# A limit of three on the gathers under way in the expert stage of a decoder block

## The diff under test

GpSimd gets one more wait ahead of each gather from the fourth on: gather j is issued once gather j-3 has landed in full (its semaphore has all 16 increments). The wait for the slot stays. The first and the third of the whole gate blocks get the same kind of wait, for gathers 29 and 30. Nothing else is changed.

```diff
--- before.py
+++ after.py
@@ -69,6 +69,7 @@
 
 TAIL = N_UNITS + N_GATHERS
 TAIL_K = KC // 2
+WINDOW = 3
 
 EIDS_AT = (0, PTOP // 2, PTOP)
 
@@ -313,6 +314,8 @@
                 if j in EIDS_AT:
                     pool.wait_ge(eid_ready, EIDS_AT.index(j) + 1)
                 pool.wait_ge(*used(n - RING))
+                if j >= WINDOW:
+                    gather_landed(pool, j - WINDOW)
                 pool.indirect_dma_start(out=unit(n)[:], out_offset=None, in_=experts,
                                         in_offset=bass.IndirectOffsetOnAxis(ap=eid[:, j:j + 1], axis=0)
                                         ).then_inc(gathered[j % RING], 16)
@@ -321,6 +324,7 @@
             for k in range(TAIL_K, KC - 1):
                 if k % 2 == 0:
                     pool.wait_ge(*used(TAIL + (k - TAIL_K) // 2 - RING))
+                    gather_landed(pool, N_GATHERS - WINDOW + (k - TAIL_K) // 2)
                 pool.dma_start(tail_block(k), gate_whole[k - TAIL_K]).then_inc(tail_loaded[k - TAIL_K], 16)
             for half, landed in enumerate((tail_loaded[-1], last_loaded)):
                 pool.dma_start(tail_block(KC - 1)[:, D // 2 * half:D // 2 * half + D // 2], gate_halves[half]
```

## The program it belongs to

```python
D_MODEL, SEQ, PEER_HEADS, PEER_NKEYS, PEER_TOPK = 1024, 256, 8, 128, 16
N_EXPERTS = PEER_NKEYS * PEER_NKEYS
...
def peer_ffn(h, w_pq, sub_keys, u_emb, v_emb):
    ...
        qry = (xb @ w_pq).reshape(t, PEER_HEADS, 2, PEER_HALF)
        sc = jnp.einsum('thpd,hpnd->thpn', qry, sub_keys, preferred_element_type=jnp.float32)
        v1, i1 = lax.top_k(sc[:, :, 0], kk)
        v2, i2 = lax.top_k(sc[:, :, 1], kk)
        ...
        top_s, pos = lax.top_k(cand, kk)
        eid = jnp.take_along_axis(cid, pos, axis=-1)
        gate = jax.nn.softmax(top_s, axis=-1)
        u = u_emb[eid]
        act = jax.nn.gelu(jnp.einsum('thkd,td->thk', u, xb, preferred_element_type=jnp.float32),
                          approximate=False)
        vv = v_emb[eid]
        return jnp.einsum('thk,thkd->td', (gate * act).astype(xb.dtype), vv)
...
        x = x + gt_f * peer_ffn(h, w_pq[layer], sub_keys[layer], u_emb[layer], v_emb[layer])
    return rmsnorm(x, norm_final_g)
```

## Baseline

| | |
|---|---|
| time, median of 3 | 288.83 us (288.47 to 289.76) |
| the profiled execution's own time | 288.56 us |
| its span (slowest core, core 3) | 286.5 us; all cores 283.4 to 286.5 us |
| busy: PE, DVE, ACT, POOL | 59%, 48%, 13%, 14% |
| read from HBM by the core | 90.86 MB, 318 GB/s over the span |
| GpSimd's DMA queue (q0, gathers and last gate blocks) | 36.00 MB |
| SyncE's DMA queue (q1, the stream) | 52.70 MB |
| issue to landing, median | gathers 33.0 us, stream 32.1 us, gate halves 37.9 us |

### One profiled run, no edit

The page is one execution under the profiler, slowest core; times in us unless marked ns, Lnnn a source line. Parts: engine busy times, 40 slices in busy tenths (PEclk is TensorE's granted clock), DMA queues, the critical chain, the costliest instruction groups (busy, mean ns, idle before and its releaser), DMA issues.

```text
span 286.5 us, 3556 instructions; the slowest of 8 cores (283.4 to 286.5 us)
## 1 busy us (share of the span) xinstructions
PE 170.1 (59%) x1423; PEld 80.3 (28%) x1423; DVE 136.4 (48%) x354; ACT 38.1 (13%) x93; POOL 40.1 (14%) x47
## 2 busy tenths in 40 slices
PE   0885295997699999997468421507433333433372
PEld 0642164444343446554143100301000000000120
DVE  3142022159980789905020940799544444445432
ACT  2430030000102201123003001221000000000020
POOL 3000000000000000000000473207752423000000
PEclk9997958899799999998759755755555555555557
DMA  6999999999999999999999999999999999999950
GB/s 150 312 328 339 335 338 328 333 340 342 332 337 343 335 340 328 343 332 345 327 343 341 335 333 325 331 334 334 334 340 333 337 329 340 331 329 331 340 190 19
DMA packets 13423, 91.21 MB, mean 318 GB/s; under 512 B 1664, under 2 KB 2064, under 8 KB 2656
## 3 DMA queue, kind: packets, MB, share of 16 engines
q1 hardware_dynamic: 7632, 52.70, 54.5%
q0 software_dynamic: 5344, 36.00, 37.4%
q10 hardware_dynamic: 432, 2.29, 2.9%
HBM read 90.86 MB, written 0.13 MB: 318 GB/s over the span
## 4 chain that ended last, share of the span: by engine, by line
DMA 47%; PE 24%; DVE 13%; another core or an unknown queue 7%; issue 4%; SPq 2%; ACT 1%; POOL 0%; DVEq 0%
DMA ring<-stream 21%; DMA ring<-gate_halves 14%; PE ps L817 13%; DMA ring<-experts,eid 12%; DVE ring L513 3%; SPq L294 2%; DVE shared L712 2%; PE ps L825 2%; PE ps L1016 1%; PE ps L1003 1%; PE ps L807 1%; PE ps L1044 1%; ACT shared L332 1%; PE ps L986 1%
## 5 line engine op out<-in xcount | busy, mean ns | idle before, releaser
L1044 PE MATMUL ps<-ring,lhs 128*32 128x256 f32 x256 | 34.7, 630 | 59.2 <-DVE lhs L703 58.9
L316 POOL DMA_INDIRECT ring<-experts,eid x32 | 34.7, 1085 | 197.9 <-DVE eid L664 157.6
L817 PE MATMUL ps<-ring,h 128*128 128x512 f32 x128 | 58.2, 611 | 0.0
L712 DVE CUSTOM_DVE_ANT_0 shared<-ring,shared 128x1024 f32<-128x1024 f32 x32 | 39.2, 1225 | 39.0 <-DMA ring<-experts,eid 38.8
L817 PEld LDWEIGHTS ps<-ring,h 128*128 128x128 f32 x128 | 24.7, 198 | 29.7 <-issue 29.6
L1044 PEld LDWEIGHTS ps<-ring,lhs 128*32 128x32 f32 x256 | 7.7, 141 | 85.6 <-issue 85.6
L513 DVE CUSTOM_DVE_ANT_0 ring<-ring,c_row 128x1024 f32<-128x1024 f32 x24 | 27.7, 1219 | 0.0
L332 ACT ACTIVATE shared<-ps 128x512 f32<-128x512 f32 (+1 forms) x16 | 7.8, 516 | 72.3 <-PE ps L825 25.1
L429 ACT ACTIVATE gelus<-dots 128x1 f32<-128x1 f32 x32 | 6.5, 203 | 79.5 <-DVE dots L712 79.5
L754 PE MATMUL ps<-ring,c_col 128*32 128x256 f32 x128 | 10.4, 457 | 9.6 <-DMA ring<-stream 9.6
L1016 PE MATMUL ps<-ring,hfT 128*32 128x256 f32 x128 | 9.9, 452 | 6.0 <-DMA ring<-stream 4.1
(11 more groups left out here) (205 smaller groups left out, 165.1 us busy)
## 6 DMA issues: line engine op xcount, KB each, us to landing
ring<-stream SPq DMA_DIRECT2D x50, 1024.0 KB, 32.1
ring<-gate_whole POOLq DMA_DIRECT2D x3, 512.0 KB, 36.9
h<-xT ACTq DMA_DIRECT2D x1, 1152.0 KB, 8.8
h<-keys_in ACTq DMA_DIRECT2D x1, 1024.0 KB, 12.0
ring<-experts,eid POOLq DMA_INDIRECT x32, 33.0
ring<-gate_halves POOLq DMA_DIRECT2D x2, 256.0 KB, 37.9
kiwi<-kiwi_in POOLq DMA_DIRECT2D x1, 288.0 KB, 10.8
tab<-tables SPq DMA_DIRECT2D x1, 192.0 KB, 30.1
```

The costliest lines, as they stand in the source:

```text
L316: pool.indirect_dma_start(out=unit(n)[:], out_offset=None, in_=experts, in_offset=bass.IndirectOffsetOnAxis(ap=eid[:, j:j + 1], axis=0)).t ...
L712: e.tensor_tensor_reduce(u_prod, unit(n)[:, 0:D], h_spread, 1.0, 0.0, ALU.mult, ALU.add, dots[:, j:j + 1]).then_inc(dot_ready, 1)
L817: last = e.matmul(ps[:, banks[c], :], h[:, k, P * c:P * c + P], block_w, start=(k == 0), stop=(k == KC - 1))
L1044: last = e.matmul(ps[quarter(dq), EXPERTS, 0:DQ], lhs[j % LHS_RING][:], unit(n)[:, first:first + DQ], start=(j == 0), stop=(j == N_GATHERS ...
```

## Measured

Change in run time: +1.2%.

With the limit of three the kernel takes 292.43 us (median of 10 runs, 292.03 to 294.03), beside 289.08 us for the kernel before on the same chip. The ratio is 1.0121, 95% interval 1.0092 to 1.0151: slower by 2.7 to 4.4 us. The profiled execution took 291.04 us, with spans of 285.3 to 289.0 us and core 7 as the slowest.

A forecast was written before the change was run, and what follows sets the result against it. The prediction took the DMA engines to bound the kernel from 200 us on. Its sum was 288.8 us + 0 us for an engine going dry; it forecast 288.9 us, range 287.3 to 292.5 us.

The forecast's parts named there:

- the term that it put at 0: Time added at the end by a DMA engine on the slowest path going dry under the limit of three: 0 us.
- What binds the stage: From 200 us on, the DMA engines, busy throughout at 335 GB/s; the 33.9 us from issue to landing is mostly queueing.
- The size of the refill: GpSimd's issue, 1.8 us, plus a start of 1.6 us: 3.4 us against 6.3 us on order, 2.9 us to spare.
- The queue of the engine that lands last does not run dry, and the term is 0: At each gather's refill, 2.9 us to spare keeps the last DMA engine supplied, adding 0 us.
- if always the same engine is last, that costs nothing: Leading DMA engines idle about 1.1 us at a gather, at no cost if the last engine never changes.
- The strongest way to a slower end: The last engine changes between gathers: a quarter of 1.1 us lost at 29 gathers, 8 us, giving 297 us; slower: 0.29.

## Review

### Why the prediction was wrong

**The main cause.** With three gathers on order the DMA engines run short of work, first in one large hole and then a little at each gather, and the stage is bound by what they move. In the means of the eight cores the rate falls from 327.8 to 290.5 GB/s at 180 to 190 us and from 333.9 to 326.0 GB/s at 200 to 270 us. With five on order, and the same waits, the kernel takes 289.14 us beside 289.17 us (ratio 1.0002, 0.9973 to 1.0031); with three the ratio is 1.0121 (1.0092 to 1.0151); with two the kernel takes 312.03 us. The forecast was 288.8 + 0 us and no difference that matters. The measured 292.43 us beside 289.08 us lies just inside its range of 287.3 to 292.5 us, but the term that it put at 0 is 3.4 us.

**What binds the stage: right.** The forecast said that the 16 DMA engines bound the end, that most of the 34 us from issue to landing was queueing, and that the bytes do not change. With five on order the time from issue to landing fell to 15.1 us at no measurable cost, so the long queue was worth nothing beyond that depth.

**The size of the refill: too small.** The refill is what passes from a landing until the engines work on the gather that it releases. It was put at 3.4 us (an issue of 1.8 us and a start of at most 1.6 us, the whole time of the output's store) against two gathers left, 6.3 us. With two gathers on order, where the engines do run empty, it can be seen: 0.8 us until GpSimd begins its issue after the landing, then 3.2 us until the engines turn to the new gather, 4.0 us. The store comes from another queue and gave no bound for a gather's start. The two gathers left are not 6.3 us of work for every engine either. An engine at its fastest (0.31 us for an 8 KB packet) takes 2.5 us for its share of a gather, so it can drain two in 5.0 us. The spare was thus 6.3 - 4.0 = 2.3 us in the mean and 1.0 us for a fast engine, not 2.9 us.

**"The queue of the engine that lands last does not run dry, and the term is 0", and "if always the same engine is last, that costs nothing": the steps that failed.** They took the last engine as a slow one with its own full queue. A transfer's semaphore counts up 16 times, the trace has each of these landings, and they say otherwise (the middle ones of the 16 are called the middle engine, the last one the last engine; the 32 gathers count from 0). Before the change the middle and the last engine needed the same time from gather 13 to gather 31, 56.7 us: the last one is hardly slower, it is behind by a distance that is there before the gathers (most transfers of the weight stream from 120 to 163 us have about 4 us between first and last landing, the gathers from the second on 4.2 to 4.8 us). After the change, when the leaders stood idle at 181 to 184 us, it caught up: on core 7 the first engine to finish gather 3 did so at 180.9 us and the first to finish gather 4 at 186.2 us, 5.3 us later, while the last ones of the two are 2.6 us apart, at 184.8 and 187.3 us. From then on no engine is far behind, and none is spared: with some 1.2 us between first and last, refill and distance make 5.2 us against the 5.0 us of a fast engine, and the last engine needs 84.6 us from gather 5 to gather 31 instead of 81.7 us (82.2 us with five on order). So what idle leaders lose nobody takes up in full: the middle engine ends 4.3 us later. The last engine's catching up gives 1.7 us back (it trails by 1.0 us at the end, not by 2.7 us), and 2.6 us remain in the profiled executions, 3.4 us in the medians of ten runs.

**The strongest way to a slower end: the right direction, another mechanism and the wrong price.** The forecast had a laggard that changes from gather to gather and leaders that stand idle 1.1 us at each of 29 gathers, and put 8 us on it. The loss is not even over the gathers. With 4.5 us between first and last, refill and distance make 8.5 us against 5.0 us, which is the hole: it opens when gathers 4 and 5 come due and costs the middle engine 1.5 us by gather 5 and 2.7 us by gather 13. Once the engines are in step, the loss is 1.5 us over 18 gathers. With the limit put on gathers from 8 on alone the hole moved from 180 to 190 us and the ratio was 1.0107 (1.0073 to 1.0141); with it on gathers 3 to 7 alone the late stretch ran at nearly the rate of before (331.8 beside 333.9 GB/s) and the ratio was 1.0079 (1.0043 to 1.0116). The first of these shows that the hole is no effect of the meeting with the weight stream.

**What stays open.** Whether it is the same engine that leads each time can't be read, since the landings don't name their engine. Before the change it is mostly the old distance that holds, but engines can also move apart anew: with the limit on gathers 3 to 7 alone the distance grew again from 1.6 us at gather 13 to 2.6 us at gather 31, and what widens it is not known. A wait for part of the 16 landings, which would have priced the words "in full" alone, was not tried. How the 0.8 us between the last block's 2.6 us and the medians' 3.4 us arises is not settled; the interval (2.7 to 4.4 us) just leaves it as scatter.

### What to carry to other kernels

Here a limit on the transfers on order was free where what was left on order when the refill was triggered outlasted the refill plus the lead of the first DMA engine over the last, the leader draining its share at its own best speed. Three on order leave two gathers, 5.0 us of work, against 4.0 + 4.5 us, and lost 1.2%; five leave four, 10.0 us, against 4.0 + 5.2 us, and lost nothing. That this sum is the limit for other depths and sizes was not tested. Read the lead from the landings of one transfer, and take the refill from a transfer of the same kind issued when the engines have little else, not from a store on another queue. Do not count the idle time of engines that lead as free until the landings show that the last engine is slower, and not only behind.

### What the runs showed of the hardware that was not expected

- A DMA share of 0.99 can hide starving: in the stretch of 200 to 270 us the share is 0.99 both before and with three on order, while the rate is 333.9 and 326.0 GB/s. With two on order the packets that lie over a hole are recorded as 0.93 us long on average, beside 0.32 us. The GB/s tell it, the share doesn't.
- With two on order the core's engines moved 410 to 418 GB/s between the holes, beside 335 GB/s when all queues are full. The Trainium skill, "HBM Reference", section "Specifications (TRN2)", states that a core streaming alone gets about 425 GB/s and about 358 GB/s when the other core of its pair streams as well. The trace agrees in kind, with its own 410 to 418 and 335 GB/s; that the other core's holes are what frees the rate was not shown. The faster drain is a smaller part of why two on order cost 22.9 us and not the 30 or more that were expected: for two gathers 7.6 us passed instead of 8.5 to 9.6 us, with 0.6 us less for the drain (2.5 instead of 3.1 us) and 1.4 us less for the refill (4.0 instead of 5.4 us).
- From the start of GpSimd's issue until the engines turn to the gather 3.2 us pass when they run empty (two on order). At the first gather, with the weight stream still queued, its first data packet starts 4.1 to 4.9 us after the issue began, on nearly all cores.
- The 16 landings of one 1 MB transfer are 3 to 7 us apart in deep queues, and the distance holds over some 30 transfers; a queue of three brings them to 1.2 us (medians of first to last).
